# The last normalisation of a decoder layer: its sums moved to ScalarE, and two row tiles taken in turn on VectorE

## What was changed

ScalarE now sums each row in two passes with an accumulator: `Identity` for the sum, then `Square` with the negative mean as its bias for the sum of squares. Both write their elementwise result over the `fb` buffer of the tile, which has been read by then. `bn_stats` and `bn_aggr` are gone. VectorE's loop is split in two functions: the first scales and adds the residual, the second normalises. VectorE calls them as add(0), add(1), normalise(0), add(2), normalise(1) and so on, and normalise(i) waits for ScalarE's square root of tile i. The buffers, TensorE's loop and the loads and stores are as they were. Two semaphores of an earlier stage are folded into others that exist (`spread_ready` into `dta_ready`, `spread_done` into `cum_done`).

```diff
+        fst = cum_t[:, 24:36].rearrange("p (x a) -> p x a", x=3)
...
             for i in range(TILES + 1):
                 rows = P if i < TILES else NS
-                act.wait_ge(var_ready, 2 * TILES + 3 + i)
-                act.activation(mv2[0:rows, i % 2, 2:3], mv2[0:rows, i % 2, 1:2], ACT.Sqrt,
-                               bias=epsc[0:rows, :]).then_inc(std_ready, 1)
+                x, drop, s = fa[i % 3][0:rows, :], fb[i % 3][0:rows, :], fst[0:rows, i % 3]
+                act.wait_ge(x_summed, i + 1)
+                st.did(act.activation(drop, x, ACT.Identity, accum_out=s[:, 0:1]))
+                st.settle()
+                act.activation(s[:, 1:2], s[:, 0:1], ACT.Copy, scale=-1.0 / D).then_inc(mean_ready, 1)
+                act.wait_ge(mean_ready, i + 1)
+                st.did(act.activation(drop, x, ACT.Square, bias=s[:, 1:2], accum_out=s[:, 2:3]))
+                st.settle()
+                act.activation(s[:, 3:4], s[:, 2:3], ACT.Sqrt, bias=epsc[0:rows, :],
+                               scale=1.0 / D).then_inc(std_ready, 1)
...
-            for i in range(TILES + 1):
+
+            def add_rows(i):
+
                 rows = P if i < TILES else NS
                 g2 = g2_p if i < TILES else g2_s
                 x = fa[i % 3][0:rows, :]
...
                 last.then_inc(f_scaled, 1)
                 dve.wait_ge(f_scaled, i + 1)
-                fin.did(dve.scalar_tensor_tensor(x, x1[0:rows, i, :], ALPHA, x, ALU.mult, ALU.add))
                 fin.settle()
-                for half in range(2):
-                    fin.did(dve.bn_stats(stats2[0:rows, 6 * half:6 * half + 6], x[:, 512 * half:512 * half + 512]))
+                dve.scalar_tensor_tensor(x, x1[0:rows, i, :], ALPHA, x, ALU.mult, ALU.add).then_inc(x_summed, 1)
+
+            def normalise(i):
+
+                rows = P if i < TILES else NS
+                x, s = fa[i % 3][0:rows, :], fst[0:rows, i % 3]
+                dve.wait_ge(x_summed, i + 1)
+                dve.wait_ge(std_ready, 2 * TILES + 3 + i)
+                fin.did(dve.reciprocal(s[:, 2:3], s[:, 3:4]))
+                fin.did(dve.scalar_tensor_tensor(x, x, s[:, 1:2], ffn_g[0:rows, :], ALU.add, ALU.mult))
                 fin.settle()
-                dve.bn_aggr(mv2[0:rows, i % 2, 0:2], stats2[0:rows, :]).then_inc(var_ready, 1)
-                dve.wait_ge(var_ready, 2 * TILES + 3 + i)
-                fin.did(dve.scalar_tensor_tensor(x, x, mv2[0:rows, i % 2, 0:1], ffn_g[0:rows, :], ALU.subtract,
-                                                 ALU.mult))
-                dve.wait_ge(std_ready, 2 * TILES + 3 + i)
-                fin.did(dve.reciprocal(mv2[0:rows, i % 2, 3:4], mv2[0:rows, i % 2, 2:3]))
-                fin.settle()
-                dve.scalar_tensor_tensor(x, x, mv2[0:rows, i % 2, 3:4], ffn_b[0:rows, :], ALU.mult,
-                                         ALU.add).then_inc(y_out, 1)
+                dve.scalar_tensor_tensor(x, x, s[:, 2:3], ffn_b[0:rows, :], ALU.mult, ALU.add).then_inc(y_out, 1)
+
+            add_rows(0)
+            for i in range(TILES + 1):
+                if i < TILES:
+                    add_rows(i + 1)
+                normalise(i)
```

More of the change, by code:

```diff
@@ L383, in build @@
         cum_done, wend_ready = sem("cum_done"), sem("wend_ready")
-        spread_ready, spread_done, dt_ready = sem("spread_ready"), sem("spread_done"), sem("dt_ready")
+        dt_ready = sem("dt_ready")
         w_landed = [sem(f"w_landed{u}") for u in range(6)]
@@ L428, in build @@
         f_summed, y_out, spread_f_ready = sem("f_summed"), sem("y_out"), sem("spread_f_ready")
-        f_scaled = sem("f_scaled")
+        f_scaled, x_summed, mean_ready = sem("f_scaled"), sem("x_summed"), sem("mean_ready")
         y_stored = [sem(f"y_stored{i}") for i in range(3)]
@@ L1476, in _ @@
             dve.tensor_tensor(spr[:, 1], widen(das, 1, NS),
-                              widen(ident[0:NS, 0:NS], 2, HEADS), ALU.mult).then_inc(spread_ready, 1)
+                              widen(ident[0:NS, 0:NS], 2, HEADS), ALU.mult).then_inc(dta_ready, 1)
             dve.wait_ge(wend_ready, 1)
             st.did(dve.tensor_tensor(wend, wend, dt_g, ALU.mult))
-            dve.wait_ge(spread_done, 1)
+            dve.wait_ge(cum_done, 2)
             dve.wait_ge(wend_ready, 2)
@@ L2235, in _ @@
                 if s == 13:
-                    pe.wait_ge(spread_ready, 1)
-                    pe.matmul(bank7, ones[0:NS, :], spread, start=True, stop=True).then_inc(spread_done, 1)
+                    pe.wait_ge(dta_ready, 3)
+                    pe.matmul(bank7, ones[0:NS, :], spread, start=True, stop=True).then_inc(cum_done, 1)
                     mod_piece(15)
```

## The program it belongs to

```python
def _layernorm(x, g, b):
    xf = x.astype(jnp.float32)
    mu = jnp.mean(xf, -1, keepdims=True)
    var = jnp.mean(jnp.square(xf - mu), -1, keepdims=True)
    return ((xf - mu) * lax.rsqrt(var + LN_EPS) * g + b).astype(x.dtype)
...
    f = _hier_moe(u2.reshape(b * L, D), ...).reshape(b, L, D)
    x = _layernorm(ALPHA * x + (1 + g2) * f, ln_ffn_g, ln_ffn_b)
```

## Where the time went without the edit

| what | value |
|---|---|
| median of three runs | 2562.43 us (2563.5, 2561.87, 2562.43) |
| span of the profiled execution | 2561.8 us |
| TensorE matmul busy, whole span | 2373.9 us (93%) |
| VectorE busy, whole span | 1693.4 us (66%) |
| ScalarE busy, whole span | 1219.7 us (48%) |
| VectorE's first work in the last stage (L2025) | starts at 2498.67 us |
| VectorE's last work in the last stage (L2042) | starts at 2558.13 us |

### Profiler output for the unedited kernel

One profiled execution on the slowest core, in us unless ns is written; L12 is line 12 of the kernel. 1 busy time (PEld: TensorE's weight loads), 2 busy tenths in 40 slices (PEclk: granted clock), 3 DMA queues, 4 the chain that ended last, 5 costly groups with the idle time before them and its releaser, 6 DMA issues.

```text
span 2561.8 us, 33615 instructions
## 1 busy us (share of the span) xinstructions
PE 2373.9 (93%) x13472; PEld 2032.9 (79%) x13472; DVE 1693.4 (66%) x2654; ACT 1219.7 (48%) x1517; POOL 357.9 (14%) x261
## 2 busy tenths in 40 slices
PE   4999999999999997899999999999659999999975
PEld 3979888898888887899999988855348888888852
DVE  5269889898898883342333211156758888988869
ACT  2336766866767764332000000000138778887850
POOL 1200000000000000001434411100002222222210
PEclk8899999999999998899999999999769999999987
DMA  9272233224323415544111131131349999999963
GB/s 337 98 274 63 81 89 100 78 66 114 90 63 85 119 34 173 151 132 128 45 50 50 42 116 39 27 103 66 118 155 367 378 380 382 379 385 379 368 226 149
DMA packets 284750, 414.99 MB, mean 162 GB/s; under 512 B 18573, under 2 KB 207765, under 8 KB 281485
## 3 DMA queue, kind: packets, MB, share of 16 engines
q1 hardware_dynamic: 261618, 362.19, 41.7%
q0 software_dynamic: 14048, 34.39, 3.6%
q10 hardware_dynamic: 8928, 16.26, 2.2%
HBM read 382.08 MB, written 48.14 MB: 168 GB/s over the span
## 4 chain that ended last, share of the span: by engine, by line
PE 61%; DVE 28%; ACT 5%; issue 3%; DMA 2%; SPq 0%; ACTq 0%; POOLq 0%; POOL 0%; DVEq 0%
PE bank L2121 6%; PE bank L2123 6%; PE bank L2122 6%; PE bank L2356 5%; PE bank L2402 5%; PE bank L2404 4%; PE bank L2403 4%; PE bank L2288 4%; DVE arena L1511 4%; PE bank L2263 2%; PE bank L2264 2%; PE bank L2265 2%; DVE arena L1533 2%; PE bank L2420 2%; PE bank L2423 2%
## 5 line engine op out<-in xcount | busy, mean ns | idle before, releaser
L2121 PE MATMUL bank<-u_hi,w_pairs 128*128 128x344 f32 x1344 | 448.8, 334 | 1.4 <-DVE u_lo L1413 1.4
L2122 PE MATMUL bank<-u_lo,w_pairs 128*128 128x344 f32 x1344 | 432.1, 322 | 0.0
L2123 PE MATMUL bank<-u_hi,w_pairs 128*128 128x344 f32 x1344 | 432.0, 321 | 0.0
L1847 DVE TENSOR_TENSOR we_parts<-u_whole,we_parts 128x2048 fp32r<-128x2048 f32 x129 | 295.8, 2293 | 63.0 <-ACT we_parts L1243 61.5
L2121 PEld LDWEIGHTS bank<-u_hi,w_pairs 128*128 128x128 f32 x1344 | 256.2, 191 | 12.2 <-issue 10.5
L1243 ACT ACTIVATE we_parts<-u_whole 128x2048 fp32r<-128x2048 f32 x129 | 247.5, 1919 | 37.7 <-PE bank L2420 24.7
L2122 PEld LDWEIGHTS bank<-u_lo,w_pairs 128*128 128x128 f32 x1344 | 255.7, 190 | 3.8 <-issue 3.8
L2123 PEld LDWEIGHTS bank<-u_hi,w_pairs 128*128 128x128 f32 x1344 | 255.2, 190 | 0.0
L2402 PE MATMUL bank<-we_parts,x_parts 128*128 128x512 f32 x512 | 213.8, 418 | 3.7 <-DVE we_parts L1847 1.9
L2404 PE MATMUL bank<-we_parts,x_parts 128*128 128x512 f32 x512 | 201.6, 394 | 0.0
L2403 PE MATMUL bank<-we_parts,x_parts 128*128 128x512 f32 x512 | 201.3, 393 | 0.0
(11 more groups left out here) (378 smaller groups left out, 5298.4 us busy)
## 6 DMA issues: line engine op xcount, KB each, us to landing
u_whole<-in_w_moe_dram SPq DMA_DIRECT2D x128, 1024.0 KB, 7.6
arena<-in_w_moe_dram SPq DMA_DIRECT2D x64, 1024.0 KB, 7.7
arena<-in_w_in_dram SPq DMA_DIRECT2D x88, 512.0 KB, 6.5
arena<-in_w_ada_dram SPq DMA_DIRECT2D x24, 1024.0 KB, 7.1
arena<-in_w_ssm_out_dram SPq DMA_DIRECT2D x48, 512.0 KB, 3.9
arena<-cum_dram ACTq DMA_DIRECT2D x62, 256.0 KB, 3.2
yb_dram<-arena POOLq DMA_DIRECT2D x8, 1032.0 KB, 5.2
arena<-yb_dram SPq DMA_DIRECT2D x6, 1376.0 KB, 8.6
```

What stands on the lines that cost most here:

```text
L1847: dve.tensor_tensor(w_los[v], wraw[slot], w_his[v].bitcast(F32), ALU.subtract).then_inc(wlo_ready, 1)
L2121: pe.matmul(out, hi[:, k, :], u_hi[:, k, at], start=(k == 0), stop=False)
L2122: pe.matmul(out, hi[:, k, :], u_lo[:, k, at], start=False, stop=False)
L2123: last = pe.matmul(out, lo[:, k, :], u_hi[:, k, at], start=False, stop=(k == KD - 1))
```

## Timing with the edit

About level: a run takes 0.49% more time than it did.

The changed kernel took 2574.72 us in the median (2573.04 to 2577.32, four runs) where the kernel before took 2562.15 us (2561.28 to 2563.5, four runs). The ratio is 1.0049, with a 95% interval of 1.0037 to 1.0061: slower by 12.6 us. The profiled run, the slowest of the four at 2577.32 us, has a span of 2575.6 us, 13.8 us longer than the span before.

The account below looks back on a forecast made before the run. The three buffers' turn was to bound the last stage: normalise(0) near 2507.4, three pairs 55 us, then 8.7 and the last store 2.4, a span of 2573.4 and time of 2574 us, 8 in 10 between 2567.5 and 2579.

Parts of the forecast that it names:

- the turn of the three buffers: Last stage, tile 0's store to tile 3's scaling: 13.4 us, filled before by two whole tiles, now by 5.2 us.
- VectorE by itself would save 13 us: Last stage, VectorE work alone: about 5.2 us a tile instead of 6.74 over nine tiles, saving 13 us.
- Two tiles take 18.3 us: Last stage: two tiles take 13.1 + 5.2 = 18.3 us where they took 13.5; the second hides behind the first.
- the three pairs: Last stage, from normalise(0) ending near 2507.4 to normalise(6) at 2562.3 us: 55 us.
- TensorE stays slow between pairs: Last stage: TensorE waits longer between pairs, staying at 5.4 to 5.9 us; at 3.70 us the time is 2568.
- ScalarE's sums take 3.4 us and mostly hide: Last stage, ScalarE: two passes of 1.05 us and two small ones, some 3.4 us, mostly behind the other tile's work.
- The last part: End of the last stage: add(8), normalise(7), a wait for ScalarE and normalise(8) make 8.7 us, before the last store.
- The other side: Last stage: buffer turn much shorter, VectorE at 5.2 us a tile, end near 2550 us; faster by over 0.2%: 0.04.

Follow-up runs that it names:

- the order alone: Changed kernel's order add(i+1), normalise(i), but mean and variance by bn_stats and bn_aggr on VectorE as before, three buffer pairs: ratio 1.0083 to the kernel before.
- the sums alone: ScalarE's sums as in the changed kernel, but VectorE adds and normalises one tile before the next, as before: 2575.58 us, ratio 1.0058 to the kernel before.

## Looking back

### Why the prediction was right

**The outcome.** 2574 us were predicted, in a range of 2567.5 to 2579; 2574.72 us were measured, 12.6 us more than before. The main cause of the slowdown is the turn of the three buffers. A buffer is stored, loaded again and summed by TensorE before VectorE can scale the tile that is three further on, and that takes 12.9 to 14.2 us. The old order did two whole tiles in that time, 13.5 us. The new order does 5.0 us of work and then waits 7.9 to 9.2 us, in front of every second tile. With five buffers in place of three and nothing else of the work altered, the changed kernel took 2549.39 us, 10.9 us less than the kernel before in runs beside it (2560.29 us); the kernel before gained nothing from the same five buffers (ratio 1.0, 0.9991 to 1.001).

**VectorE by itself would save 13 us.** Held. Its instructions shrank by 13.5 us in sum, and 10.9 us of that were seen once the buffers did not bind. The waits that are left in that kernel account for the rest: two for ScalarE, 1.5 us together (one behind the load of a table in the first tile, one in the last tile, which has no other tile to hide behind), and two short ones for TensorE, also 1.5 us together.

**Two tiles take 18.3 us.** The forecast was that the stage goes in pairs of tiles: a turn of the buffer, then 5.2 us of work for the tile that had waited, with the second tile hidden in the next turn. Held: normalise(0), (2), (4) and (6) ended at 2508.5, 2527.6, 2545.7 and 2565.0 us, so the three pairs took 19.1, 18.1 and 19.3 us, 56.5 us where 55 were forecast. The second tile of each pair did hide behind the first. That the order and not ScalarE causes it was shown with the order alone: with bn_stats back on VectorE it took 2582.35 us in the median, about 22 us more than the kernel before, with waits of 6.7 to 7.1 us for TensorE before every second tile.

**TensorE stays slow between pairs.** The forecast gave TensorE 5.4 to 5.9 us for the eight matmuls of a tile and not 3.70, since it idles between pairs; with 3.70 us throughout the time was to be 2568. Held for the first tile of a pair, with a wider spread, and not for the second. The eight matmuls took 6.14, 5.14 and 6.27 us after idle times of 8 to 11 us, and 3.70 us where only 1.15 us had passed. The busy times by stretch of the changed kernel (from and to in us, length, busy us of each engine; the third number from the end is the granted clock, the share of its full speed that TensorE was allowed, then DMA share and GB/s):

```profile
2535.39:2538.00 2.61, 2.61 (x3) 1.17 (x4) 0.00 (x0) 0.00 (x0) 0.00 (x0) 0.50 0.24 53
...
2541.66:2545.36 3.70, 3.70 (x8) 1.43 (x8) 3.63 (x5) 2.17 (x4) 0.00 (x0) 1.00 0.00 0
```

The granted clock is 0.50 in the first, the level of 1.2 GHz, just after 9.22 us without a matmul, and 1.00 in the second, 2.4 GHz. The slow start costs 1.4 to 2.6 us (5.14 and 6.27 less 3.70) of each wait of 7.9 to 9.2 us. It follows the wait and lengthens it, and does not make it: in the changed kernel with five buffers the matmuls of two tiles still took 5.40 us each (granted clock 0.68), and VectorE waited for TensorE only 1.5 us after its first tile. A kernel in which TensorE is kept busy between the pairs was not tried.

**ScalarE's sums take 3.4 us and mostly hide.** Right in kind, a little too large. From the first pass to the end of the square root they took 3.0 us (2525.05 to 2528.03 us). With the sums alone and the old order, where they can't hide, VectorE waited 3.12 us for them in seven of nine tiles and longer in the other two, and the kernel took 2575.58 us; in the changed kernel VectorE waited 1.5 us in all.

**What was sized wrongly.** normalise(0) was put at 2507.4 us and ended at 2508.5: the load of the square root's table, 1.28 us, moved into the path of the first tile and made VectorE wait 0.97 us, which the forecast had not seen, and the stage began 0.23 us later. The three pairs took 1.5 us more than forecast: the turns took 13.9, 12.9 and 14.2 us where 13.1 had been put, with 6.1 and 6.3 us of TensorE in the long ones. The forecast itself had read 13.4 us for the turn from the kernel before and gave no reason for the 13.1. The last part, from the end of normalise(6) to that of normalise(8), took 8.2 us for 8.7. These three make 2.1 of the 2.2 us by which the profiled span, 2575.6 us, is over the forecast of 2573.4. That the time came within 0.7 us is in part luck. The profiled run is the slowest of the four, and the median time of 2574.72 us belongs to a span of about 2573.0 us. And the forecast added 0.6 us to go from span to time, where every run whose span is on record shows 1.7 to 1.8 us between the two. With that the forecast's span would have given some 2575.1 us, still inside the range.

**The other side.** The strongest rival was that the turn of a buffer proves short and the kernel ends near 2550 us. In the changed kernel the turn was not short, but the number is near the one that the kernel takes when the turn is not in the way: 2549.39 us with five buffers.

### What to carry to other kernels

When work on a tile is split in two and the next tile is put in between, each buffer is freed later in the round, so count again how much work lies between the freeing of a buffer and the first use of its next content, and hold it against the turn of the buffer (store, load, first engine) read from the timeline. Here VectorE, which did not wait once after its first tile, had 13.5 us of work for a first turn of 13.4 us (the next three took 11.4 to 12.9 us): no wait in the profile does not mean that there is slack. If the split is wanted, give it the buffers in the same step; both halves alone and the whole were slower without them. Whether four buffer pairs would do was not tried.

### What the runs showed of the hardware

A table load can move without being touched. Before, the load for the square root ran in idle time ahead of the stage; now the two accumulating passes stand in front of the first square root, and the load follows them, in VectorE's path. The first is from the timeline of the kernel before, the second from that of the changed kernel.

```profile
2483.71 1.28 ACT L1312 ACT_TABLE_LOAD   x1
```

```profile
2503.95 0.19 ACT L1318 ACTIVATION_READ_ACCUMULATOR u_whole<-u_whole,arena 128x1 f32 x1
2504.16 1.28 ACT L1320 ACT_TABLE_LOAD   x1
2505.45 0.29 ACT L1320 ACTIVATE arena<-arena 128x1 f32<-128x1 f32 x1
...
2505.84 0.16 DVE L2049 RECIPROCAL arena<-arena 128x1 f32<-128x1 f32 x1 [0.97 <-ACT arena L1320]
```

It cost 0.97 us of waiting on VectorE. No later tile loads a table: after this one load Identity, Copy, Square and Sqrt ran through the other eight tiles without another. The Trainium skill (ScalarE: Activation LUTs, What ACT_TABLE_LOAD costs) gives about 1283 ns for the load, which the trace agrees with, and about 1380 ns more for a drain, 2.66 us a switch; here the load starts 0.02 us behind the pass before it and the square root runs 0.01 us behind the load, so the switch cost 1.3 us.

Each accumulating pass of 1,024 elements brings an instruction of its own that reads the accumulator. These groups by line and shape on ScalarE are those of the changed kernel's last stage; the first pass (L1314, Identity) takes 1055 ns, near the 1050 ns of a plain pass of that length in an earlier stage of the kernel before. The second (L1318, Square, with its bias from a tile) takes 1148 ns; which of the two differences costs the 0.09 us was not tried.

```profile
L1318 ACT ACTIVATE u_whole<-u_whole,arena 128x1024 f32<-128x1024 f32 x8 | 9.2, 1148 | 0.3
L1314 ACT ACTIVATE u_whole<-u_whole 128x1024 f32<-128x1024 f32 x8 | 8.4, 1055 | 56.5 <-DVE u_whole L2041 56.5
...
L1318 ACT ACTIVATION_READ_ACCUMULATOR u_whole<-u_whole,arena 128x1 f32 x8 | 1.5, 186 | 0.0
L1314 ACT ACTIVATION_READ_ACCUMULATOR u_whole<-u_whole 128x1 f32 x8 | 1.5, 186 | 0.0
```

The tile of 8 sample rows costs as much as one of 128 rows on VectorE and on ScalarE: in the changed kernel its last pass on VectorE took 1.27 us where that of the full tiles took 1.28, and its summing pass on ScalarE 1.05 us where theirs took 1.06. So one of the nine turns of the stage is spent on 8 rows.
